# Moving the last tile's LRU into the second FFN, the first norm ahead of the constants, and a new split of the PSUM banks

## The edit

- **LRU of tile 7.** It leaves the tail and is spread over the slots of the second FFN's first tile, on PE, ACT, DVE and in the stores. For tiles 0 to 6 it stays, and its steps from the gates on come one step later; keys and values come two steps later. The eight products that make `XM` come in one step, not in two. The places of the key and value buffers are permuted, and the loads of keys wait for what lies where they land.
- **Banks.** In phase one the FFN has three banks (0, 1, 2) where it had four, and the mixer's part five where it had four. In the tail, scores get two banks and the product with the values two (`2, 7`), where it was three and one.
- **Start.** The vector of gains is loaded first; the weights' loads wait for the eight inputs of tile 0; the first norm comes ahead of the constants, the rotary angles and sines on DVE and ACT.
- **Output projection.** The wait for the eight heads is split over the four channel groups.

```diff
-TAIL = 47
+TAIL = 48
...
 def pre_units(i, v):
...
-    if 28 <= v < 32:
-        out.append(("kp", i, v - 28))
-    if 32 <= v < 36:
-        out.append(("vp", i, v - 32))
-    if v >= 18 and (v - 18) % 6 == 0 and (v - 18) // 6 < 4:
-        out += [("wx", i, (v - 18) // 6), ("wg", i, (v - 18) // 6)]
-    if v >= 22 and (v - 22) % 6 == 0 and (v - 22) // 6 < 4:
-        out += [("br", i, (v - 22) // 6), ("bi", i, (v - 22) // 6)]
+    if 30 <= v < 34:
+        out.append(("kp", i, v - 30))
+    if 34 <= v < 38:
+        out.append(("vp", i, v - 34))
+    if i < NT - 1:
+        out += lru_units(i, v - 18)
+    return out
+
+
+def lru_units(i, w):
+
+    out = []
+    for c in range(4):
+        if w == 6 * c:
+            out += [("wx", i, c), ("wg", i, c)]
+        if w == 6 * c + 5:
+            out += [("br", i, c), ("bi", i, c)]
     return out
...
-            put((7,) if a == 0 else (6 + h % 2,), ("pv", a, h))
+            put((2, 7) if a == 0 else (6 + h % 2,), ("pv", a, h))
...
-            put((0, 1, 2, 7), *([("g", n, s), ("u", n, s)] if s < 22 else [("d", n, s - 22)]))
+            put((0, 1, 2), *([("g", n, s), ("u", n, s)] if s < 22 else [("d", n, s - 22)]))
             for i, v in active(n, s):
-                put((3, 4, 5, 6), *pre_units(i, v))
+                put((3, 4, 5, 6, 7), *pre_units(i, v))
...
         for t in tail_steps(v):
-            put_attention((0, 1, 2), 0, t)
+            put_attention((0, 1), 0, t)
...
                 put_attention((3, 4, 5), a, t)
+            if n == NT:
+                put(banks, *lru_units(NT - 1, s))
...
@@ sync: start, and the store of tile 7's LRU in phase two @@
+                e.dma_start(out=VEC[:], in_=vecs[:, :]).then_inc(d_vec, 16)
                 for c in range(8):
                     load_input(0, c)
-                e.dma_start(out=VEC[:], in_=vecs[:, :]).then_inc(d_vec, 16)
...
+                        c, w = divmod(SLOTS * (n - NT) + s - 12, 6)
+                        if w == 0 and 0 <= c < 4:
+                            e.wait_ge(s_yl, 4 * (NT - 1) + c + 1)
+                            e.dma_start(out=YLd[NT - 1, c, :, :], in_=CVB[c % 2]).then_inc(d_yl7[c % 2], 16)
...
@@ gpsimd: ahead of the weights' loads of tile 0 @@
+                for c in range(8):
+                    e.wait_ge(d_hi[c], 16)
                 for k in range(38):
...
@@ tensor @@
                     if c == 0:
                         e.wait_ge(d_yl, 64 * (a + 1))
-                        e.wait_ge(s_y, 8 * a + 8)
                     for kc in range(8):
+                        if c == 0 and kc >= 4:
+                            e.wait_ge(s_y, 8 * a + 2 * (kc - 4) + 2)
...
                         main(n, s)
+                        if n == NT:
+                            units(NT - 1, lru_units(NT - 1, s))
...
@@ scalar: lru_step (gates k 5 -> 6, decay k 7 -> 8, root k 9 -> 10), start, phase two @@
-                    for c in range(4):
-                        lru_step(i, c, v - 18 - 6 * c)
+                    if i < NT - 1:
+                        for c in range(4):
+                            lru_step(i, c, v - 18 - 6 * c)
...
+                for c in range(8):
+                    e.wait_ge(d_hi[c], 16)
+                    square(("pre", 0), c, HI[c])
+                rstd(("pre", 0), 1024, RS)
                 e.wait_ge(s_lt, 1)
                 e.activation(out=LT[:, 4:8], in_=LT[:, 20:24], func=AF.Exp, scale=-1.0).then_inc(s_ex, 1)
                 e.wait_ge(s_lt, 2)
                 sines(0)
                 sines(1)
-                for c in range(8):
-                    e.wait_ge(d_hi[c], 16)
-                    square(("pre", 0), c, HI[c])
-                rstd(("pre", 0), 1024, RS)
...
                             e.activation(out=SG[J % 2], in_=bank(("g", n, s)), func=AF.Tanh, scale=0.5).then_inc(s_si, 1)
+                            if n == NT:
+                                for c in range(4):
+                                    lru_step(NT - 1, c, s - 6 * c)
                             probs(a, half, t1)
...
@@ vector: lru_step (k 6 -> 7, 8 -> 9, 10 -> 11), XM, start, phase two @@
-                    if v in (16, 17):
-                        if v == 16:
-                            e.wait_ge(s_rs, NORM[("prem", i)] + 1)
-                            if i > 0:
-                                e.wait_ge(s_wg, 4 * i)
-                        for c in range(4 * (v - 16), 4 * (v - 16) + 4):
+                    if v == 16:
+                        e.wait_ge(s_rs, NORM[("prem", i)] + 1)
+                        if i > 0:
+                            e.wait_ge(s_wg, 4 * i)
+                        for c in range(8):
                             e.scalar_tensor_tensor(out=XM[c], in0=HF[c], scalar=VEC[:, 16 + c:17 + c], in1=RS, op0=ALU.mult, op1=ALU.mult).then_inc(s_xm, 1)
...
+                e.memset(ONES[:], 1.0).then_inc(s_const, 1)
+                for j in range(4):
+                    add(("pre", 0), j)
+                e.wait_ge(d_vec, 16)
+                normed(0, 0, 8)
                 constants()
                 angles(0)
                 angles(1)
-                for j in range(4):
-                    add(("pre", 0), j)
-                normed(0, 0, 8)
...
+                        if n == NT:
+                            for c in range(4):
+                                lru_step(NT - 1, c, s - 6 * c)
```

More of the change, by code:

```diff
@@ L183, in put_attention @@
             h = (t - LAG) // nkc
-            put((7,) if a == 0 else (6 + h % 2,), ("pv", a, h))
+            put((2, 7) if a == 0 else (6 + h % 2,), ("pv", a, h))
     for n in range(NT):
         for s in range(SLOTS):
-            put((0, 1, 2, 7), *([("g", n, s), ("u", n, s)] if s < 22 else [("d", n, s - 22)]))
+            put((0, 1, 2), *([("g", n, s), ("u", n, s)] if s < 22 else [("d", n, s - 22)]))
             for i, v in active(n, s):
-                put((3, 4, 5, 6), *pre_units(i, v))
+                put((3, 4, 5, 6, 7), *pre_units(i, v))
             if s == 20 and n < NT - 1:
-                put((3, 4, 5, 6), ("ss", "pre", n + 1))
+                put((3, 4, 5, 6, 7), ("ss", "pre", n + 1))
     for v in range(TAIL):
@@ L379, in build @@
         KVN0 = 6656
-        KT = [b16(KV0 + KVN0 * b, 4096).rearrange("p (h t) -> p h t", h=8) for b in range(NT)]
-        VV = [b16(KV0 + KVN0 * b + 4096, 2560).rearrange("p (s x) -> p s x", s=4) for b in range(NT)]
+        KVP = [KV0 + KVN0 * b for b in (0, 1, 7, 2, 3, 4, 5, 6)]
+        KT = [b16(KVP[b], 4096).rearrange("p (h t) -> p h t", h=8) for b in range(NT)]
+        VV = [b16(KVP[b] + 4096, 2560).rearrange("p (s x) -> p s x", s=4) for b in range(NT)]
         ATT0, ATT1 = 0, 93696
@@ L403, in values_and_ones @@
             o = 640 * (kc % 4) + 160 * (h // 2) + 64 * (h % 2)
-            return b16(KV0 + KVN0 * (kc // 4) + 4096 + o, 96)
+            return b16(KVP[kc // 4] + 4096 + o, 96)
         def both_heads(V):
@@ L427, in build @@
         d_yls = sems("d_yls", 2)
+        d_yl7 = sems("d_yl7", 2)
         d_kv = sems("d_kv", 2)
@@ L760, in first_part @@
                             e.dma_start(out=QTd[i, h, :, :], in_=QTS[h % 4][0:96, :]).then_inc(d_qts[h % 4], 16)
-                    if 30 <= v < 34:
-                        j = v - 30
+                    if 32 <= v < 36:
+                        j = v - 32
                         e.wait_ge(s_kt, 4 * i + j + 1)
                         e.dma_start(out=KTd[i, 2 * j:2 * j + 2, :, :].rearrange("h p t -> (h p) t"), in_=KTS[j % 2]).then_inc(d_kts[j % 2], 16)
-                    if 34 <= v < 38:
-                        s = v - 34
+                    if 36 <= v < 40:
+                        s = v - 36
                         e.wait_ge(s_vo, 4 * i + s + 1)
                         e.dma_start(out=Vd[i, s, :, :], in_=VS[s % 2]).then_inc(d_vs[s % 2], 16)
-                    if v >= 28 and (v - 28) % 6 == 0 and (v - 28) // 6 < 4:
-                        c = (v - 28) // 6
+                    if i < NT - 1 and v >= 29 and (v - 29) % 6 == 0 and (v - 29) // 6 < 4:
+                        c = (v - 29) // 6
                         e.wait_ge(s_yl, 4 * i + c + 1)
@@ L774, in load_keys @@
                 def load_keys(a):
+                    if a == 2:
+                        e.wait_ge(s_qm, 8 * NT)
+                        e.wait_ge(s_vo, 4 * NT)
+                    if a == 3:
+                        e.wait_ge(d_kts[0], 16 * 2 * NT)
+                        e.wait_ge(d_kts[1], 16 * 2 * NT)
+                        e.wait_ge(d_krs, 16 * NT)
+                        e.wait_ge(s_wg, 4 * (NT - 1) + 1)
+                    if a == 4:
+                        e.wait_ge(s_wg, 4 * NT)
+                    if a == 5:
+                        e.wait_ge(d_yl7[0], 32)
+                        e.wait_ge(d_yl7[1], 32)
                     e.wait_ge(d_kts[0], 16 * 2 * (a + 1))
@@ L792, in load_yl @@
                     for b in (0, 1):
-                        e.wait_ge(d_yls[b], 16 * 2 * (a + 1))
```

(47 more changed lines are left out.)

## The computation

```python
f = swiglu(rms_norm(h, g_ffn1_pre), w_ffn1_gate, w_ffn1_up, w_ffn1_down)   # 1024 -> 2816 -> 1024
h = h + 0.5 * rms_norm(f, g_ffn1_post)
m = hybrid_mixer(rms_norm(h, g_mix_pre), positions, ...)
h = h + rms_norm(m, g_mix_post)
f = swiglu(rms_norm(h, g_ffn2_pre), w_ffn2_gate, w_ffn2_up, w_ffn2_down)
h = h + 0.5 * rms_norm(f, g_ffn2_post)

def hybrid_mixer(h, ...):
    x_lru, gate, q_lat, kv_lat, k_rope_raw = split(h @ w_in)
    y_lru = rg_lru(causal_conv(x_lru)) * gelu(gate)      # 512 wide: gated linear recurrence in time
    y_mla = mla(q_lat, kv_lat, k_rope_raw, positions)    # 8 heads, chunk-causal attention
    return concatenate([y_lru, y_mla]) @ w_out
```

## Baseline

| | before |
|---|---|
| time, median of 3 runs | 3475.61 us (3454.14 to 3612.72) |
| profiled execution, its own time | 3467.41 us |
| its span, slowest core (all: 3419.7 to 3465.9) | 3465.9 us |
| PE busy | 2951.0 us, 85% |
| ACT busy | 1781.0 us, 51% |
| DVE busy | 1562.8 us, 45% |
| PE's share of the chain that ended last | 60% |

### Profiler output for the unedited kernel

One profiled execution on the slowest core, in us unless ns is written; L12 is line 12 of the kernel. 1 busy time (PEld: TensorE's weight loads), 2 busy tenths in 40 slices (PEclk: granted clock), 3 DMA queues, 4 the chain that ended last, 5 costly groups with the idle time before them and its releaser, 6 DMA issues.

```text
span 3465.9 us, 46645 instructions; the slowest of 8 cores (3419.7 to 3465.9 us)
## 1 busy us (share of the span) xinstructions
PE 2951.0 (85%) x12758; PEld 1304.4 (38%) x13016; DVE 1562.8 (45%) x2280; ACT 1781.0 (51%) x2934; POOL 269.2 (8%) x393
## 2 busy tenths in 40 slices
PE   2849989898889889965478999899999899899997
PEld 0314434343434333322123444444444344344443
DVE  2303454546464545366644454543534424423542
ACT  1203555656564645444633536557477387488321
POOL 0100202020111111030200000000000000000000
PEclk9979999999999998876689999999999999999998
DMA  6996565656564745440425363452633623512564
GB/s 150 210 214 195 147 182 146 189 143 192 138 197 136 194 132 154 118 120 32 128 68 178 102 200 118 135 167 90 187 104 107 199 68 99 175 53 95 174 206 146
DMA packets 180596, 501.46 MB, mean 145 GB/s; under 512 B 23008, under 2 KB 23008, under 8 KB 179424
## 3 DMA queue, kind: packets, MB, share of 16 engines
q1 hardware_dynamic: 158736, 414.30, 38.7%
q0 software_dynamic: 21616, 84.17, 11.9%
HBM read 451.46 MB, written 108.27 MB: 161 GB/s over the span
## 4 chain that ended last, share of the span: by engine, by line
PE 60%; DVE 14%; DMA 10%; issue 7%; ACT 6%; SPq 2%; POOL 1%; DVEq 0%; another core or an unknown queue 0%; ACTq 0%; POOLq 0%
PE ps L915 20%; PE ps L930 14%; PE ps L895 7%; PE ps L883 7%; PE ps L940 5%; PE ps L992 4%; DVE AR L1494 2%; DMA AR<-h 2%; DMA AR<-dn1b 2%; DVE AR L1363 2%; DMA AR<-gu1b 1%; SPq L600 1%; DVE AR L1366 1%; PE ps L871 1%; DVE AR L1406 1%
## 5 line engine op out<-in xcount | busy, mean ns | idle before, releaser
L915 PE MATMUL ps<-AR 128*128 128x512 bf16 x5494 | 1357.2, 389 | 103.5 <-DMA AR<-gu1b 51.7
L915 PEld LDWEIGHTS ps<-AR 128*128 128x128 bf16 x5632 | 561.8, 100 | 774.6 <-issue 207.1
L1097 ACT ACTIVATE AR<-ps 128x512 bf16<-128x512 f32 (+3 forms) x1152 | 631.8, 565 | 328.3 <-PE ps L883 145.0
L930 PE MATMUL ps<-AR 128*128 128x512 bf16 x2740 | 735.7, 391 | 25.4 <-DMA AR<-dn1b 11.2
L895 PE MATMUL ps<-AR 128*96 128x512 bf16 (+3 forms) x1152 | 439.6, 382 | 69.8 <-DVE AR L1497 69.8
L883 PE MATMUL ps<-AR 96*128 96x512 bf16 (+3 forms) x1152 | 435.6, 378 | 45.7 <-ACT AR L1097 19.7
L930 PEld LDWEIGHTS ps<-AR 128*128 128x128 bf16 x2816 | 283.2, 101 | 350.4 <-issue 75.9
L1519 DVE TENSOR_TENSOR AR<-AR,ps 128x512 bf16<-128x512 f32 x176 | 120.5, 686 | 497.6 <-PE ps L915 308.2
L1494 DVE RECIPROCAL AR<-ps 32x512 f32<-32x512 f32 x64 | 214.6, 3354 | 269.2 <-PE ps L895 268.0
L1554 DVE SCALAR_TENSOR_TENSOR AR<-AR,ps 128x512 f32<-128x512 f32 x176 | 120.7, 686 | 453.2 <-ACT AR L1257 452.5
L1206 ACT ACTIVATE AR<-ps 128x512 f32<-128x512 f32 x176 | 104.7, 595 | 335.2 <-PE ps L915 330.5
(11 more groups left out here) (132 smaller groups left out, 2244.7 us busy)
## 6 DMA issues: line engine op xcount, KB each, us to landing
AR<-gu2b SPq DMA_DIRECT2D x176, 512.0 KB, 3.6
AR<-gu1b SPq DMA_DIRECT2D x154, 512.0 KB, 6.0
AR<-dn2b SPq DMA_DIRECT2D x128, 352.0 KB, 3.0
AR<-dn1b SPq DMA_DIRECT2D x112, 352.0 KB, 3.4
AR<-xT SPq DMA_DIRECT2D x128, 256.0 KB, 6.4
h<-AR SPq DMA_DIRECT2D x128, 256.0 KB, 4.0
AR<-h SPq DMA_DIRECT2D x128, 256.0 KB, 4.4
AR<-woutb SPq DMA_DIRECT2D x32, 512.0 KB, 3.5
```

Of the source, the lines that this page charges most:

```text
L915: ins = e.matmul(ps, lhsT=Wv[:, o:o + 128], rhs=XN[kc], start=kc == 0, stop=kc == 7)
L930: ins = e.matmul(ps, lhsT=Wv[:, o:o + 128], rhs=HID[j], start=j == 0, stop=j == 21)
L1097: e.activation(out=pt(a, t)[:, qlo:T], in_=ps[:, qlo:T], func=AF.Exp, scale=SCALE).then_inc(s_p, 1)
```

## Forecast, written ahead of the run

PE was taken to bound the kernel. Start -24, tail -12 and -35, phase one -20 and phase two's first tile +22 sum to -69 us from about 3467, 3398 us; 3402 likeliest as gains overlap, range 3360 to 3450.

## Measured

Run time went down by 3.7%.

| | before | after |
|---|---|---|
| time, median | 3519.74 us, 4 runs (3454.14 to 3612.72) | 3338.66 us, 4 runs (3327.81 to 3736.96) |
| ratio | | 0.9625, 95% interval 0.9534 to 0.9716 |
| profiled execution, its own time | 3467.41 us | 3333.11 us |
| spans of the cores | 3419.7 to 3465.9 us | 3300.0 to 3331.3 us |

The account below looks back on a forecast made before the run.

Parts of the forecast that it names:

- net -20 us: Phase one: one more bank and later steps save some 45 us over seven tiles; stalls from three FFN banks leave -20 us.
- Three banks for the FFN: First FFN: every DVE burst stalls PE, 15 us or more a tile, 140 us over the phase, about 3545 us; slower 0.06.
- The start: Kernel start: norm first keeps weights flowing, about 29 us of idle DMA goes, some is given back: -24 us.
- The tail: Between the FFNs: a second bank for values, -12 us, and tile 7's LRU leaving, -35 us with the following norm.
- The second bank for the product of probabilities and values: Tail, 1497 to 1603 us: values stop waiting for the previous head's division, DVE becomes the limit: -12 us.
- The LRU's leaving: Tail from 1603 us: tile 7's LRU matmuls, DVE work and in-order waits go; with the following norm -35 us.
- Phase two's first tile: Second FFN's first tile takes the LRU: 72 matmuls, 15.6 us, and some waits: +22 us.

## Review

### Why the prediction was right in direction and about half in size

The kernel became faster (ratio 0.9625, interval 0.9534 to 0.9716). About 69 us had been forecast to go; the cores lost 125 (mean span 3440.6 to 3315.3 us), and the median, 3338.66 us, lies under the range of 3360 to 3450.

The main cause of the measured outcome is phase one, the first FFN with the mixer's first part in its slots: its tiles 2 to 7 took 1069.6 us before and 988.1 after, -81.5 us, 13.6 a tile. The step that failed is the term "net -20 us" for it. The forecast let half of PE's waits there go (45 us), charged 25 for the FFN's three banks, and priced each wait at its length. Measured over four tiles, of the 70.6 us of waits before only the hold behind the queries stayed, with 9.5; waits for the SiLU (1.7 before) and for weights came to 28.3; and nearly the same matmuls took 18.3 us less. These runs show where the gain came from (time of the six tiles; `XM` is the mixer's normed input, the scan is the step of the LRU's recurrence that ends a chunk):

| kernel | phase one, us |
|---|---|
| before | 1069.6 |
| before, `XM` in one step | 1059.6 |
| before, `XM` in one step and ahead of the scan on DVE | 1032.6 |
| changed, `XM` in two steps (two cores) | 1036 |
| changed, the scan of the last chunk ahead of `XM` | 1019.3 |
| changed, LRU steps, keys and values early as before | 1014.4 |
| changed, four banks and four as before | 996.3 |
| changed | 988.1 |

- **An order on one engine.** The forecast counted PE's wait for `XM`, about 7 us a tile, as something that a bank and a later step would halve. It came from DVE's order: the scan of the tile before stood in the same slot ahead of `XM`. `XM` in one step and the LRU one step later together turn that round. Moving just that scan ahead again in the changed kernel cost 31 us of phase one (1010.8 to 1028.8 us on the eight cores, against 979.5 to 998.1) and gave the ratio 0.9723 instead of 0.9625; making `XM` in two steps again cost 48 (two cores). In the kernel before, putting `XM` ahead brought 27 us beyond the single step, which by itself was worth no measurable time (ratio 0.9979, 0.9952 to 1.0007).
- **Two parts for one wait.** The rest came from the waits behind the query banks and for the copy of the convolution's output. With the steps early, the new banks are worth 45 us (1059.6 to 1014.4, kernels that in phase one's tiles differ in the banks alone); with the steps late, 8 (little above the spread of the cores). With the old banks and `XM` ahead, the later steps are worth 36 (1032.6 to 996.3). Each does most of the other's work, so undoing one alone doesn't show its worth: undoing the steps cost 26 us, no more than the scan's order by itself.
- **The clock.** A tile ran 18.6 us at 1.2 GHz before and 3.3 after, and after a 7.34 us wait 24 matmuls took 8.19 us instead of 5.79. In four tiles 32.8 us less waiting came with 18.3 us less of PE's busy time, and the forecast had nothing for the second.
- **Three banks for the FFN** were feared to stall PE at every burst of DVE, up to a time of 3545 us. They do stall it, but nearly all for the SiLU on ACT and not for DVE: 20.5 us in four tiles. With four banks that wait falls to 0.8 us, but the hold behind the queries returns with 11.7.

The start was right in mechanism and size: -24 us forecast, because idle DMA would go, and -20 measured. The first norm came 48.5 us earlier, and PE lost 27.5 of that in tile 0 to waits for constants, angles and late positions. The net fits what the DMA gained: its share over the first 240 us was 0.88 before, and over the first 220 us 0.97 after, about the same work in 20 us less. No run undid the start by itself.

The tail was right in size, -47 forecast and -51 measured, and right in mechanism. The second bank for the product of probabilities and values brought 15.7 us in its stretch (82.7 with one bank, 67.0 with two), 12 forecast. The LRU's leaving brought 33 us (35 forecast, with the norm).

Phase two's first tile was mis-sized: +22 us forecast, +41 measured. The LRU in it accounts for 34 (281.5 us with it, 247.7 with the LRU back in the tail). The forecast had 15.6 us of matmuls and about 6 of waits. The waits that come with the LRU there were 12.7 us (4.0, 3.3, 3.1 and 2.3, for ACT and DVE), and the time at 1.2 GHz in the tile went from 53.9 us with the LRU in the tail to 65.3 with it here, some 6 us of lost time. The other 7 us came with the rest of the change (41.0 us at 1.2 GHz before, 53.9 with the LRU in the tail); which part of it brought them is not shown. So the part of the change that its name speaks of moves 33 us out of one stage and 34 into the next: with the LRU in the tail again the kernel has the ratio 0.9621 (0.9595 to 0.9647).

Not settled: the rest of phase two is 9 to 16 us shorter in the changed kernel and in all those made from it (1488 to 1494 us) than in the kernel before and those made from that (1503 to 1504). PE's wait for the heads at the output projection fell from 42.6 to 34.3 us over the span, which fits the wait that was split, but no run undid that. The times of three kernels have no interval: the changed one with `XM` in two steps, the changed one with the tail's banks as before, and the one before with `XM` ahead of the scan.

### What to carry to other kernels

Where engines run in a fixed order, ask of each long wait what stands ahead of the awaited instruction on its own engine: one instruction moved past another (the scan behind `XM`) was worth 31 us, more than the move that the change was named for. Undo parts one at a time and also in pairs or alone: here one part was worth nothing alone, and two others did the same work. Before moving work out of a half-idle stage, ask what it will cost where it goes: here 33 us left the tail and 34 came back in the next stage, of which only 15.6 were the moved matmuls.

### What the runs showed of the hardware

A short wait cost PE more than its length here: with waits down by 8 us a tile, PE's busy time for the same matmuls fell by 4.6 us a tile, while the time at 1.2 GHz went from 18.6 to 3.3 us a tile and the granted clock of four tiles from 0.95 to 0.99. DMA was at a share of 0.98 from 40 to 80 us in the kernel after, where it was 0.28 before, and yet tile 0 kept under half of the gain of 48.5 us: the transfers ran some 20 us earlier, no more, and PE waited for the copied weights in tile 1 of both kernels, 37 to 40 us at the longest.
